# A decoder layer in one launch: attention scores of two units at once, in row tiles of 64

**Trace summary.** How to read it: one execution, slowest core, us unless ns; L and a number is a source line. 1 busy time by engine, 2 the same in 40 slices (tenths; PEclk the granted TensorE clock), 3 DMA queues, 4 the chain that set the end, 5 groups by cost and what they waited for, 6 DMA issues and landing times.

```text
span 164.8 us, 2342 instructions; the slowest of 8 cores (159.7 to 164.8 us)
## 1 busy us (share of the span) xinstructions
PE 151.5 (92%) x880; PEld 107.3 (65%) x880; DVE 86.0 (52%) x154; ACT 67.2 (41%) x102; POOL 45.0 (27%) x40
## 2 busy tenths in 40 slices
PE   6999499979999999999999999996999999999930
PEld 4568388868888878843777785863865654575710
DVE  0277855666866749652171405347059833562083
ACT  3243334255335374102662364376389331045000
POOL 6803033031133020000406035349996500000000
PEclk9999969999999999999999999999999999999996
DMA  6899999999999999999069999999969999700001
GB/s 119 252 228 321 294 273 333 338 307 347 330 308 288 292 348 336 341 318 250 39 198 296 286 281 305 317 342 360 352 234 287 277 339 332 194 14 4 0 0 66
DMA packets 13248, 41.80 MB, mean 254 GB/s; under 512 B 1650, under 2 KB 2162, under 8 KB 13236
## 3 DMA queue, kind: packets, MB, share of 16 engines
q1 hardware_dynamic: 12452, 40.39, 77.8%
q10 hardware_dynamic: 784, 1.26, 3.3%
HBM read 41.34 MB, written 0.30 MB: 253 GB/s over the span
## 4 chain that ended last, share of the span: by engine, by line
PE 65%; DMA 16%; issue 6%; DVE 5%; POOL 3%; ACT 2%; SPq 1%; DVEq 0%; POOLq 0%; ACTq 0%
PE ps L895 13%; DMA raw<-in_stream 11%; PE ps L941 9%; PE ps L858 8%; PE ps L860 7%; PE ps L859 7%; DMA before_kt<-in_stream 5%; PE ps L891 5%; PE ps L1170 3%; PE ps L1014 3%; PE ps L1068 2%; PE ps L1031 2%; POOL raw_lo L442 2%; POOL c_bc L460 2%; PE ps L1045 1%
## 5 line engine op out<-in xcount | busy, mean ns | idle before, releaser
L742 DVE CUSTOM_DVE_ANT_0 lg<-ps,tb 128x512 f32<-128x512 f32 x12 | 8.3, 692 | 28.0 <-PE ps L860 27.9
L448 POOL TENSOR_TENSOR h_lo<-h_full,h_hi 128x512 fp32r<-128x512 f32 x8 | 10.4, 1296 | 40.7 <-ACT h_full L556 40.7
L460 POOL TENSOR_TENSOR c_bc<-raw,c_bc 128x1024 f32<-128x1024 f32 x7 | 16.7, 2385 | 9.2 <-ACT raw L540 8.9
L500 ACT ACTIVATE lg<-lg,small 128x512 f32<-128x512 f32 x12 | 8.7, 724 | 18.9 <-DVE small L742 18.9
L941 PE MATMUL ps<-raw,ho 128*64 128x512 f32 x64 | 15.4, 603 | 0.0
L639 DVE TENSOR_TENSOR raw_lo<-raw,w_hi 128x1024 fp32r<-128x1024 f32 x7 | 9.4, 1340 | 9.8 <-ACT w_hi L486 9.8
L858 PE MATMUL ps<-w_hi,h_hi 128*128 128x512 f32 x32 | 12.9, 402 | 1.6 <-POOL raw_lo L442 1.6
L486 ACT ACTIVATE w_hi<-raw 128x1024 fp32r<-128x1024 f32 x10 | 10.6, 1057 | 8.6 <-DMA raw<-in_stream 8.5
L895 PE MATMUL ps<-h_lo,w_hi 128*128 128x512 f32 x48 | 13.2, 393 | 0.0
L556 ACT ACTIVATE h_hi<-raw,small 128x512 fp32r<-128x512 f32 x6 | 4.9, 815 | 19.6 <-DVE small L649 19.6
L895 PE MATMUL ps<-h_hi,w_hi 128*128 128x512 f32 x48 | 12.8, 403 | 0.0
(11 more groups left out here) (177 smaller groups left out, 300.4 us busy)
## 6 DMA issues: line engine op xcount, KB each, us to landing
raw<-in_stream SPq DMA_DIRECT2D x62, 512.0 KB, 11.6
before_kt<-in_stream SPq DMA_DIRECT2D x5, 512.0 KB, 8.4
tb<-in_stream SPq DMA_DIRECT2D x3, 512.0 KB, 14.0
raw<-in_stream SPq DMA_DIRECT2D x6, 256.0 KB, 16.0
tb<-bias_rows ACTq DMA_DIRECT2D x4, 272.0 KB, 10.2
before_kt<-in_stream SPq DMA_DIRECT2D x1, 256.0 KB, 8.8
tb<-in_stream SPq DMA_DIRECT2D x1, 256.0 KB, 11.7
lg<-in_xo SPq DMA_DIRECT2D x1, 256.0 KB, 8.9
```

The lines of the kernel that those rows point to most:

```text
L448: nc.gpsimd.tensor_tensor(hlv[:, k, :], h_full[:, SEQ * (k % 2):SEQ * (k % 2) + SEQ], hhv[:, k, :].bitcast(F32), ALU.subtract).then_inc(hl ...
L460: nc.gpsimd.tensor_tensor(gacc[:, :], slot(PLACE["gate", m]), gacc[:, :], ALU.add).then_inc(gate_used, 1)
```

**Timings so far.**

| | before |
|---|---|
| time, median of 3 runs | 166.98 us (166.31 to 168.31) |
| profiled execution, its own time | 166.58 us |
| its span on the slowest core | 164.8 us |
| spans of the 8 cores | 159.7 to 164.8 us |
| TensorE (PE) busy | 151.5 us, 92% |
| VectorE (DVE) busy | 86.0 us, 52% |
| ScalarE (ACT) busy | 67.2 us, 41% |
| GpSimd (POOL) busy | 45.0 us, 27% |
| DMA | 41.80 MB, mean 254 GB/s |
| the chain that ended last | PE 65%, DMA 16%, issue 6%, DVE 5%, POOL 3%, ACT 2% |
| idle of PE ended by ACT (line 556) | 3.1 us, at 20 and 34 us |
| idle of PE ended by POOL (line 442) | 1.6 us |
| granted TensorE clock, mean of that core | 0.980 |

**Computes.**

```python
h = x * (1 + scl[:, None]) + shift[:, None]
qa, ka, va, za, qb, kvb, gb, zb = jnp.split(h @ w_in, IN_OFFSETS, axis=-1)
# first mixer, 8 heads: dilated windows (128,1), (512,4), (2048,16), merged by softmax weights
o_a = dilated_attention(heads(qa, H_A) * qscale, heads(ka, H_A), heads(va, H_A), rel_bias[:, :H_A].T)
# second mixer, 8 query heads in 2 groups of 4 that share keys: compressed, selected, window keys
kc = compress(k_c, cmp_pe[0], cmp_w1[0], cmp_w2[0])
vc = compress(v_c, cmp_pe[1], cmp_w1[1], cmp_w2[1])
o_b = nsa_attention(q_b, kc, vc, k_s, v_s, k_w, v_w, jax.nn.sigmoid(gb), tbl_b)
y = jnp.concatenate([o_a * jax.nn.silu(za), o_b * jax.nn.silu(zb)], axis=-1) @ w_out
return layer_norm(ALPHA * x + (1 + gate[:, None]) * y, ln_g, ln_b)

# scores, in both mixers
logits = jnp.einsum('bgrnqd,bgnkd->bgrnqk', qb, kb).astype(jnp.float32)
logits = jnp.where(mask, logits + bias[:, :, None], NEG)
```

**Patch.** The queries of the second mixer are kept in dense tiles (high and low), those of the first mixer in one fp32 tile that isn't split, and so are the keys of the first mixer (`KF`). `scores(n)` runs for even `n` only and makes units `n` and `n + 1`: for the second mixer three passes, each of two products, on rows 0 to 63 and on rows 64 to 127 of the array, into two banks; for the first mixer four plain fp32 products with tiles of 64 by 64, one in each quarter of the array. Since both banks are written at once, TensorE waits until VectorE has read both units of the pair before. The order of heads in bias rows and branch gates follows, and the branch gates take 12 columns in place of 24. The low part of the last value piece (`VA[3]`) is made by VectorE after unit 4 and no longer by GpSimd. The ring has 16 slots in place of 13, and 8 early pieces in place of 10.

```diff
...
-NRAW = 13
-EARLY = 10
-IN_KT = 6
+NRAW = 16
+EARLY = 8
+IN_KT = 4
...
-    return n in VA[1:]
+    return n in VA[1:3]
...
-        kt = sb("kt", 6 * 2 * SEQ, F32R)
+        with nc.sbuf_tensor("kt_lo", [P, IN_KT * PC], F32R) as kt_lo:
+            pass
+        kt = sb("kt", 2 * 2 * SEQ, F32R)
+        kf = sb("kf", 4 * SEQ)
...
-        qd_hi = sb("qd_hi", PAIRS * P, F32R)
-        qd_lo = sb("qd_lo", PAIRS * P, F32R)
+        qb_hi = sb("qb_hi", R_B * OWN, F32R)
+        qb_lo = sb("qb_lo", R_B * OWN, F32R)
+        qa = sb("qa", R_B * OWN)
...
-        K = kt[:, :].rearrange("p (m l t) -> p m l t", m=6, l=2)
+        KB = kt[:, :].rearrange("p (m l t) -> p m l t", m=2, l=2)
+        KF = kf[:, :].rearrange("p (m t) -> p m t", m=4)
...
-        QDH = qd_hi[:, :].rearrange("p (r t) -> p r t", r=PAIRS)
-        QDL = qd_lo[:, :].rearrange("p (r t) -> p r t", r=PAIRS)
+        QH, QL, QF = (t[:, :].rearrange("p (r t) -> p r t", r=R_B) for t in (qb_hi, qb_lo, qa))
...
-            split_lo(VA[3])
-            lo_wait(pool, VA[3])
+            pool.wait_ge(gate_used, 3)
...
-                nc.scalar.activation(K[:, K_ORDER[order], 0, :], bank(b), ACT.Copy).then_inc(k_hi, 1)
+                tile = K_ORDER[order]
+                dst = KB[:, tile, 0, :] if tile < 2 else KF[:, tile - 2, :]
+                nc.scalar.activation(dst, bank(b), ACT.Copy).then_inc(k_hi, 1)
...
-            def queries_hi(m):
+            def queries_hi():
 
                 act.wait_ge(qt_done, 1)
-                act.wait_ge(consts_set, 7)
-                src = half_pairs(bank(QT_BANK), m)
-                for a in range(2):
-                    o = slice(HD * a, HD * a + HD)
-                    ins = nc.scalar.activation(QDH[o, 4 * m:4 * m + 4, HD * a:HD * a + HD], src[o], ACT.Copy,
-                                               scale=-HD ** -0.5)
-                ins.then_inc(qd_his, 1)
+                for m, dst in ((0, QH), (1, QF)):
+                    nc.scalar.activation(dst, half_pairs(bank(QT_BANK), m), ACT.Copy, scale=-HD ** -0.5)\
+                        .then_inc(qd_his, 1)
...
-            for order, b in enumerate((6, 7, 2, 3)):
-                keys_lo(order, b)
+            keys_lo(2, 2)
+            keys_lo(3, 3)
...
-            def queries_lo(m):
-                dve.wait_ge(qd_his, 2)
-                src = half_pairs(bank(QT_BANK), m)
-                for a in range(2):
-                    o = slice(HD * a, HD * a + HD)
-                    d = slice(HD * a, HD * a + HD)
-                    ins = low(QDL[o, 4 * m:4 * m + 4, d], src[o], QDH[o, 4 * m:4 * m + 4, d], -HD ** -0.5)
-                ins.then_inc(qd_los, 1)
-
-            queries_lo(0)
-            queries_lo(1)
-            keys_lo(5, 5)
+            dve.wait_ge(qd_his, 2)
+            low(QL, half_pairs(bank(QT_BANK), 0), QH, -HD ** -0.5).then_inc(qd_los, 1)
...
                 kind, _, r = UNITS[n]
-                dve.wait_ge(qk_done, n + 1)
+                dve.wait_ge(qk_done, n // 2 + 1)
...
+                if i == 4:
+                    split_lo(VA[3])
...
             def scores(n):
-                kind, tile, r = UNITS[n]
+
+                tile, r = UNITS[n][1:]
                 if n == 0:
                     pe.wait_ge(qd_his, 1)
                     pe.wait_ge(qd_los, 1)
-                if n < 2:
-                    pe.wait_ge(k_lo, 4)
+                    pe.wait_ge(k_lo, 2)
                 else:
-                    pe.wait_ge(lg_set, n - 1)
-                if kind == "a":
-                    pe.wait_ge(qd_los, 2)
-                    pe.wait_ge(k_lo, 6)
-                b = S_BANK + n % 2
-                if kind == "cmp":
-                    pe.wait_ge(kcl_set, 1)
-                    for r in range(R_B):
-                        ins = three(bank(b, CW * r, CW), QDH[:, r, :], QDL[:, r, :], kc_hi[:, :], kc_lo[:, :], True, True)
+                    pe.wait_ge(lg_set, n)
+                if n == 8:
+                    pe.wait_ge(qd_his, 2)
+                    pe.wait_ge(k_hi, 6)
+                if r < 4:
+                    for p in range(3):
+                        q, key = (QH, QL)[p == 2][:, r:r + 2, :], KB[:, tile, p == 1]
+                        for g in range(2):
+                            i = slice(HD * g, HD * g + HD)
+                            ins = mm(bank(S_BANK + g), q[i].rearrange("p r t -> p (r t)"), key[i], start=p == 0,
+                                     stop=p == 2, skip_group_check=True)
                 else:
-                    ins = three(bank(b), QDH[:, r, :], QDL[:, r, :], K[:, tile, 0, :], K[:, tile, 1, :], True, True)
+                    for j in range(2):
+                        for half in range(2):
+                            i, o = slice(HD * half, HD * half + HD), HD * (half ^ j)
+                            ins = mm(bank(S_BANK + j)[o:o + HD, :], QF[i, r - 4 + j], KF[i, tile - 2 + j],
+                                     start=True, stop=True, skip_group_check=True)
+                ins.then_inc(qk_done, 1)
+
+            def scores_cmp(n):
+
+                pe.wait_ge(lg_set, n)
+                pe.wait_ge(kcl_set, 1)
+                for n in range(4):
+                    for p in range(3):
+                        q, key = (QH, QL)[p == 2][:, 2 * (n // 2):2 * (n // 2) + 2, :], (kc_hi, kc_lo)[p == 1]
+                        i = slice(HD * (n % 2), HD * (n % 2) + HD)
+                        ins = mm(bank(S_BANK + n % 2, CW * (n // 2), CW), q[i].rearrange("p r t -> p (r t)"), key[i, :],
+                                 start=p == 0, stop=p == 2, skip_group_check=True)
                 ins.then_inc(qk_done, 1)
...
+                if i == CMP_UNIT:
+                    scores_cmp(i)
+                elif i % 2 == 0:
+                    scores(i)
...
```

More of the change, by code:

```diff
@@ L173, in build @@
         gp = small[:, 56:68].rearrange("p (b r) -> p b r", b=3)
-        eg = small[:, 92:116]
+        eg = small[:, 92:104]
         mv = small[:, 116:118]
@@ L283, in part @@
                 if at < IN_KT:
-                    return kt[:, PC * at:PC * (at + 1)]
+                    return kt_lo[:, PC * at:PC * (at + 1)]
                 if at < EARLY:
@@ L339, in evac_ends @@
             if kind == "cmp":
-                src = bank(T_BANK)[0:CW, :].rearrange("p (r g t) -> p g r t", r=R_B, g=2)
-                return [(src[:, g], PTC[:, g]) for g in range(2)]
+                src = bank(T_BANK)[0:CW, :].rearrange("p (r g x) -> p g r x", r=2, g=2)
+                return [(src[:, g], PTC[:, g].rearrange("p (a h) t -> p a (h t)", a=2)) for g in range(2)]
             src = bank(T_BANK).rearrange("p (m g t) -> p m g t", m=NT, g=2)
@@ L344, in evac_ends @@
                 return [(src, PTA[:, r - 4])]
-            return [(src, PTB[:, UNITS[n][1], :, :, r, :])]
+            return [(src, PTB[:, UNITS[n][1], :, r % 2, 2 * (r // 2):2 * (r // 2) + 2, :])]
         def evac_waits(eng, n):
@@ L358, in bias_rows @@
             for half in range(2):
-                h0, step, r0 = (half, 2, 4) if late else (H_A + R_B * half, 1, 0)
-                src = bass.AP(rows.tensor, h0 * TROW, [[1, HALF_OWN], [step * TROW, 4], [1, TW]])
+                h0, r0 = (R_B * half, 4) if late else (H_A + R_B * half, 0)
+                src = bass.AP(rows.tensor, h0 * TROW, [[1, HALF_OWN], [TROW, 4], [1, TW]])
                 eng.dma_start(T[OWN * half:OWN * half + HALF_OWN, r0:r0 + 4, :], src).then_inc(t_in, 16)
@@ L432, in _ @@
                                         pattern=[[-1, P]], channel_multiplier=1).then_inc(consts_set, 1)
-            nc.gpsimd.memset(qd_hi[:, :].bitcast(F32), 0.0).then_inc(consts_set, 1)
-            nc.gpsimd.memset(qd_lo[:, :].bitcast(F32), 0.0).then_inc(consts_set, 1)
             nc.gpsimd.memset(bt[:, :], 0.0).then_inc(consts_set, 1)
@@ L466, in _ @@
             pool.wait_ge(t_act, 1)
-            pool.wait_ge(consts_set, 7)
+            pool.wait_ge(consts_set, 5)
             nc.gpsimd.tensor_copy(TC[:, :, 0:N_CMP], T[:, 0:R_B, CMP_LEN - 1:SEQ:CMP_STRIDE]).then_inc(tc_set, 1)
@@ L580, in _ @@
             queries_y()
-            queries_hi(0)
-            queries_hi(1)
+            queries_hi()
             keys_hi(5, 5, ka_done, 2)
             act.wait_ge(gb_done, 1)
-            nc.scalar.activation(eg, bank(OB_BANK, 0, 24), ACT.Exp, scale=-1.0).then_inc(gb_exp, 1)
+            nc.scalar.activation(eg, bank(OB_BANK, 0, 12), ACT.Exp, scale=-1.0).then_inc(gb_exp, 1)
             bias_copy(0)
@@ L675, in keys_lo @@
             def keys_lo(order, b):
+                tile = K_ORDER[order]
                 dve.wait_ge(k_hi, order + 1)
-                low(K[:, K_ORDER[order], 1, :], bank(b), K[:, K_ORDER[order], 0, :], 1.0).then_inc(k_lo, 1)
+                low(KB[:, tile, 1, :], bank(b), KB[:, tile, 0, :], 1.0).then_inc(k_lo, 1)
             def blocks_of(v):
                 dve.wait_ge(p1_done, 8 - v)
-                dve.wait_ge(consts_set, 7)
+                dve.wait_ge(consts_set, 5)
```

(65 more changed lines are left out.)

**Effect.** Change in run time: -3.6%.

The changed kernel takes 160.59 us (median of 4 runs) against 166.64 us of the kernel before, measured beside it: a ratio of 0.964, with a 95% interval of 0.9595 to 0.9685, or 6.05 us less. The profiled execution took 160.28 us; its span on the slowest core is 158.5 us (154.8 to 158.5 over the cores), against 164.8 us.

A forecast was written before the change was run, and what follows sets the result against it. TensorE was taken to bound the stretch from the scores' start to the output projection; 2.8 + 0.6 + 1.6 - 0.4 = 4.6 us less, 166.98 to 162.4 us, with a range of 160.0 to 166.0 us.

The forecast's parts named there:

- Direction and time: Whole kernel: 166.98 to 162.4 us; chances 0.82 faster by over 1%, 0.11 within 1%, 0.07 slower by over 1%.
- The second mixer's pairs: Second mixer's scores: row halves side by side, a pair costs 0.69 instead of 1.38 us, four times: 2.8 us less.
- The first mixer's pairs: First mixer's scores: four fp32 products abreast, a pair costs 1.08 instead of 1.38 us, twice: 0.6 us less.
- The wait: TensorE's wait for the last value piece's low part goes, by VectorE making it faster and three more ring slots: 1.6 us.
- New waits: TensorE ahead of a pair's scores, which need both banks read: 0.4 us more.
- The strongest way to the other side: Row halves not side by side, first-mixer pairs 2.16 us each, the 1.6 us wait kept: 168.6 us; slower by over 1%: 0.07.

**Why the time fell, and why the forecast was nearly right.**

**The main cause is less work on TensorE, which was busy all the time in this stretch.** The scores, made in units of two heads and two units at a time, cost it 4.3 us less: 1.84 us in the second mixer (four pairs of units at 0.46 us each, by the distance of equal products in both traces), 1.62 us in the first (its three stretches changed by +0.05, -0.63 and -1.70 us, of which the compressed unit has 0.66), 0.66 us in the compressed unit (1.44 to 0.78 us) and 0.2 us in the products of the branch gates ahead of the first unit, which take 12 columns in place of 24 (1.26 to 1.04 us). They fell because products of half height and quarter size run side by side: with a pair's products forced on one row half, each pair of the second mixer took 1.58 us in place of 0.89 us, and with a pair of the first mixer on two quarters in place of four, it took 1.86 us in place of 1.02 us. The second cause is a wait: 1.05 us on the median core and 1.84 us on the slowest (11.18 and 11.97 us to 9.67 us, less 0.46 us for the pair).

Point by point, what was forecast and what came:

- **Direction and time.** 162.4 us was forecast and 160.59 us came, within 160.0 to 166.0 us; 4.6 us less was forecast, 6.05 us were measured. The reading that TensorE bounds this stretch, so that work taken from it is time, holds: the stretches shrank by the same amounts on all cores. That the sum came within 1.5 us is partly luck, as the terms for the two mixers erred by 1.0 us each in opposite directions.
- **The second mixer's pairs, 2.8 us forecast, 1.84 us measured.** A pair of units was to cost 0.69 us in place of 1.38 us, since products on the two row halves run side by side. The mechanism was right and the size too large: both prices used the 0.23 us from start to start within a row of equal products and left out what stands around a pair. The last product ahead of another tile shape takes 0.32 us to the next start, and the first one behind the change 0.34 us. So a pair takes 0.89 us and delays what follows by 0.11 us, 1.00 us in all. Before, the unit that stood behind products of its own shape added 0.68 us, and the one behind products of 128 by 64 took 0.80 us (101.70 to 102.50 us), 1.48 us in all, so 0.48 us went by these steps and 0.46 us by the stretches. The Trainium skill, page "TensorEngine Tiling (Array Packing)", section "Tiling Modes", says that a change of the tiling mode drains TensorE. The trace agrees for the product ahead of the change: 0.32 us to the next start where a tile of 128 by 64 follows, 0.23 us where a transposition with the same 128 by 128 follows (114.18 to 114.41 us in the changed kernel). The longer first step is not the change's alone: it is 0.31 us behind those transpositions too (114.77 to 115.08 us).
- **The first mixer's pairs, 0.6 us forecast, 1.62 us measured.** The new price was right (1.08 us forecast, 1.02 us measured); the old one was wrong. 0.69 us a unit was read in the second mixer, in a row of equal products, while these four units stood between products of other shapes and took 0.80 to 1.02 us, 3.6 us together against 2.0 us for the two pairs.
- **The compressed unit, nothing forecast, 0.66 us measured.** This unit holds the scores of the compressed keys, twelve products before and after, and was left out of the sum. They start two at a time now, so 1.44 us became 0.78 us. That was the largest omission.
- **The wait, 1.6 us forecast, 1.05 to 1.84 us measured.** The wait was TensorE's for the low part of the last value piece. The size was right, and of the two reasons given, that VectorE makes this part sooner and that a deeper ring brings the piece sooner, the first carries it. With the low part of the last value piece back on GpSimd, behind a gate sum, TensorE waited 1.3 us with 16 slots in the ring; with 13 slots and the low part on VectorE it had no such wait. The two changes matter together in another way. With neither of them (13 slots, the low part on GpSimd) the faster scores made TensorE wait 1.3 to 3.8 us, depending on the core, and where it waited 3.8 us it lost 2.3 us more at half clock. That kernel took 164.35 us, 1.6 us less than before and not 4.3.
- **New waits, 0.4 us forecast, none measured.** VectorE had read both units of a pair in time at every pair: no wait of TensorE for them is in the profile of any core. With 13 slots in the ring, VectorE made the low part later, and one core had such a wait, of 0.6 us.
- **The strongest way to the other side, 168.6 us, needed row halves that don't overlap.** They do, as the 1.58 us on one half against 0.89 us on two show.
- The 0.33 us at the end of the kernel, where nothing was changed, stay unexplained. A part of them is a shorter pause of VectorE behind the last small products.

**What to carry to other kernels.**

Where heads of 64 make a contraction of 64, block-diagonal operands waste half of the array: put the two heads on the two row halves, each into a bank of its own, and both run in about the time of one. Price the removed products where they stand, not where equal ones stand in a row, and count about 0.1 us for the last product ahead of a change of tile shape and 0.1 us for the first one behind it. When TensorE gets faster ahead of a piece that is made elsewhere, look for the queue that it stands in: the gain can turn into a wait, and a long wait can cost the clock too (3.8 us of waiting, 2.3 us more at half clock).

**What the runs showed of the hardware that was not expected.**

- The two row halves don't follow one program order. With three products for rows 0 to 63 issued ahead of three for rows 64 to 127, a pair still took 0.90 us (100.76 to 101.66 us), and the other half's first product started 0.010 us after the first of all, ahead of two that were issued before it. The Trainium skill, page "TensorE: Matmul & The Clock Gate", section "Part 3: Packing small matmuls — row/col tiling", tells of products that start and end in program order, without reordering. In this run they did not, and the measurement decides.
- TensorE's waits of 1.3 to 1.6 us in the scores left the granted clock at 1.00. In the kernel with the change of the scores alone, three cores waited 1.8, 3.0 and 3.8 us at one place; the clock fell to 0.50 there, and the stretch grew by 1.6, 1.6 and 2.3 us beside the wait.
- Four plain fp32 products of 512 columns with tiles of 64 by 64, one in each quarter, took 1.02 us together; on two quarters 1.86 us.
